# A hybrid decoder layer on one core: decay projection in four column groups, sample queries spread by DMA, softplus pieces on ScalarE

**Profiler page.** One profiled execution on the slowest core, in us unless ns is written; L12 is line 12 of the kernel. 1 busy time (PEld: TensorE's weight loads), 2 busy tenths in 40 slices (PEclk: granted clock), 3 DMA queues, 4 the chain that ended last, 5 costly groups with the idle time before them and its releaser, 6 DMA issues.

```text
span 2224.5 us, 23863 instructions
## 1 busy us (share of the span) xinstructions
PE 1648.8 (74%) x8104; PEld 769.9 (35%) x8104; DVE 1413.9 (64%) x2595; ACT 610.5 (27%) x1755; POOL 802.3 (36%) x909
## 2 busy tenths in 40 slices
PE   7999975889999377776966777365767555765559
PEld 5737631448556233333213433011212111211112
DVE  3587779898627757465464789556756556666452
ACT  2212211431111143343132222132242323232221
POOL 0122122233355133433434434343444444445330
PEclk9999977999999789898989988767888877867779
DMA  4366397788899399999999999999999999999990
GB/s 147 129 227 208 107 350 264 266 282 316 299 339 342 137 421 419 420 420 415 383 418 405 419 416 400 420 416 407 403 422 417 417 421 412 418 420 421 392 421 35
DMA packets 149547, 767.05 MB, mean 345 GB/s; under 512 B 20448, under 2 KB 22032, under 8 KB 81712
## 3 DMA queue, kind: packets, MB, share of 16 engines
q0 software_dynamic: 105632, 645.98, 72.4%
q1 hardware_dynamic: 43792, 119.54, 14.8%
HBM read 757.26 MB, written 5.56 MB: 343 GB/s over the span
## 4 chain that ended last, share of the span: by engine, by line
DMA 38%; PE 34%; DVE 13%; issue 5%; ACT 4%; POOL 4%; SPq 0%; DVEq 0%; POOLq 0%; ACTq 0%
DMA arena<-experts_in,arena 36%; PE bank L1984 8%; PE bank L1572 5%; DVE arena L154 5%; POOL arena L643 4%; PE bank L1626 3%; DVE arena L1516 3%; PE bank L1657 3%; DVE arena L1105 2%; DVE arena L1117 2%; PE bank L1907 2%; PE bank L1878 2%; PE bank L1967 2%; DMA arena<-cache_v_in 1%; ACT arena L154 1%
## 5 line engine op out<-in xcount | busy, mean ns | idle before, releaser
L1984 PE MATMUL bank<-arena 64*64 64x512 f32 x4096 | 655.5, 771 | 480.3 <-ACT arena L1047 466.2
L1516 DVE CUSTOM_DVE_ANT_0 arena<-arena 128x1024 f32<-128x1024 f32 x512 | 622.7, 1227 | 531.7 <-DMA arena<-experts_in,arena 529.3
L643 POOL DMA_INDIRECT arena<-experts_in,arena x512 | 585.8, 1144 | 844.1 <-PE bank L1984 695.1
L1984 PEld LDWEIGHTS bank<-arena 64*64 64x64 f32 x4096 | 161.2, 161 | 930.8 <-ACT arena L1047 687.3
L1038 ACT ACTIVATE arena<-arena 128x2 f32<-128x2 f32 x256 | 52.0, 203 | 930.0 <-DVE arena L1516 929.8
L612 POOL DMA_DIRECT2D arena<-cache_k_in x256 | 137.8, 538 | 438.9 <-DVE arena L1117 368.4
L1117 DVE TENSOR_TENSOR arena<-arena 128x1024 f32<-128x1024 f32 x128 | 156.4, 1223 | 28.5 <-ACT arena L154 17.6
L1105 DVE TENSOR_REDUCE arena<-arena 128x16 f32<-128x1024 f32 x128 | 155.1, 1214 | 0.0
L154 ACT ACTIVATE arena<-bank 128x512 f32<-128x512 f32 (+7 forms) x133 | 58.4, 449 | 323.5 <-PE bank L1572 116.1
L1572 PE MATMUL bank<-arena 128*128 128x260 f32 x512 | 122.0, 397 | 5.0 <-DVE arena L154 5.0
L1042 ACT ACTIVATE arena<-arena 128x1 f32<-128x1 f32 x512 | 122.8, 287 | 8.4
(11 more groups left out here) (98 smaller groups left out, 1606.1 us busy)
## 6 DMA issues: line engine op xcount, KB each, us to landing
arena<-cache_k_in POOLq DMA_DIRECT2D x256, 256.0 KB, 4.7
arena<-w_stream_in SPq DMA_DIRECT2D x120, 512.0 KB, 6.8
arena<-cache_v_in SPq DMA_DIRECT2D x128, 256.0 KB, 5.7
arena<-cache_v_in POOLq DMA_DIRECT2D x128, 256.0 KB, 5.9
arena<-experts_in,arena POOLq DMA_INDIRECT x520, 12.6
arena<-xT_in SPq DMA_DIRECT2D x2, 1040.0 KB, 6.4
arena<-x_rows_in SPq DMA_DIRECT2D x2, 1024.0 KB
arena<-arena SPq DMA_DIRECT2D x8, 256.0 KB, 6.5
```

The source lines that it names most:

```text
L643: pool.indirect_dma_start(gring[:, s, :], None, A["experts"], bass.IndirectOffsetOnAxis(ap=rows[:, i * RING_G + s:i * RING_G + s + 1], axi ...
L1516: last = V.tensor_tensor_reduce(gring[:, s, 0:D], gring[:, s, 0:D], x_rows, 1.0, 0.0, ALU.mult, ALU.add, dot[:, s:s + 1])
L1984: last = mm(bank[2 * r + c2][out, :], diag[rows, s], gring[rows, s, cols], start=start, stop=True, skip_group_check=True)
```

**Timings so far.**

- median of the runs: 2230.51 us
- profiled execution, its own time: 2226.2 us
- span of its trace: 2224.5 us
- TensorE, VectorE, ScalarE busy: 1648.8, 1413.9, 610.5 us
- chain that ended last, by engine: DMA 38%, PE 34%, DVE 13%, ACT 4%
- `w_stream_in` tile of 512 KB, issue to landing: 6.8 us
- `xT_in`, two transfers of 1040 KB, issue to landing: 6.4 us
- first product of cached keys on VectorE starts at: 88.68 us

**Computes.**

```python
xn = rmsnorm(h, norm1_g)                       # 512 prompt tokens and 8 samples, 1024 wide
qa, ka, va, qb, kb, vb, rb, ab, gza, gzb = split(xn @ w_in)      # ab: 16 columns
# stick-breaking attention, 8 heads of 64; samples read 4096 cached keys and values each
z = q . k / sqrt(64) + bias_h
log_beta = log_sigmoid(z);  log_keep = where(s < t, log_sigmoid(-z), 0)
w = where(s < t, exp(log_beta + later_sum(log_keep)), 0);  ya = w @ v
# gated linear attention; its decay has low rank
log_a = log_sigmoid(ab @ w_alpha + b_alpha) / 16
...
h += (sig(g_a) * ya @ w_up_a + sig(g_b) * yb @ w_up_b) @ w_o
h += peer(rmsnorm(h))                          # 128 experts of 16384 for each token, gathered rows
h += (p @ w_ple) * sigmoid(rmsnorm(h) @ w_ple_gate)
```

**Modification.** Three things. The 16-column projection `ab` accumulates eight K tiles in four groups of 32 PE columns (k mod 4), two tiles each; the second projection sums the four partial results over partitions, for which `w_alpha` is loaded at four places and the padded weights are zeroed first. The sample queries are transposed to 8 rows, written to DRAM, and read back to all 128 partitions (16 KB each). In attention ScalarE takes `Abs` and `Relu` of the scores from PSUM in place of `Identity`; the diagonal mask is added ahead of them, and VectorE is left with one addition of `Relu` and the logarithm.

```diff
+            sp.wait_ge(ab_clear, 2)
+            sp.dma_start(abw[:, :, 0:RANK], A["w_ab"]).then_inc(wab_landed, 16)
+            for g in range(4):
+                sp.dma_start(alw[32 * g:32 * g + RANK], A["w_alpha"]).then_inc(wab_landed, 16)
...
-            stream(8, 16)
+            stream(8, 9)
+            sp.wait_ge(qb_taken, 1)
+            sp.dma_start(scratch_q, q_rows).then_inc(qb_out, 16)
+            sp.wait_ge(qb_out, 16)
+            sp.dma_start(view("xT")[:, 0:NB * PAGE_ROW], scratch_q.rearrange("b c -> (b c)").partition_broadcast(P)).then_inc(qb_landed, 16)
+            stream(9, 16)
...
-            for b in range(NB):
-                act.wait_ge(qb_ready, b + 1)
-                c.also(A_, qbc[:, b], bank[6 + b % 2][:, :], ACT.Copy, signal=qb_taken)
+            act.wait_ge(qb_ready, 1)
+            c.also(A_, q_rows, bank[6][0:NB, :], ACT.Copy, signal=qb_taken)
...
             def head_logits(h):
+                logits, soft = head_area(h)
+                for out, function in ((soft, ACT.Abs), (logits, ACT.Relu)):
...
+                        c.also(A_, out[...], bank[Z_BANKS[h % 2][n]][:, 0:w], function, bias=bias_row[:, h:h + 1], signal=att_l)
...
-            dve.wait_ge(qb_taken, NB)
+            dve.wait_ge(qb_landed, 16)
...
-                dve.wait_ge(att_l, 4 * h + 3)
-                c.also(absolute, soft, logits, signal=att_r)
                 keys(1)
-                dve.wait_ge(att_l, 4 * h + 4)
-                c.also(V.scalar_tensor_tensor, out=soft, in0=logits, scalar=0.0, in1=soft, op0=ALU.max, op1=ALU.add)
-                c.settle()
-                far = ...; near = ...; keep = ...
-                c.also(V.tensor_tensor, far, far, keep, ALU.mult)
-                c.also(V.tensor_tensor, near, near, keep, ALU.mult, signal=att_sp)
+                dve.wait_ge(att_l, 7 * (h + 1))
+                c.also(V.tensor_tensor, soft, logits, soft, ALU.add, signal=att_sp)
...
                 for k in range(KD):
-                    last = mm(out, abw[:, k], xn[:, k, a:b], start=(k == 0), stop=(k == KD - 1))
+                    rows = slice(32 * (k % 4), 32 * (k % 4) + 32)
+                    last = mm(out[rows], abw[:, k], xn[:, k, a:b], start=(k < 4), stop=(k >= 4), skip_group_check=True)
...
-            for b in range(NB):
-                if b >= 2:
-                    pe.wait_ge(qb_taken, b - 1)
-                for m in range(4):
-                    last = mm(bank[6 + b % 2][:, m * P:m * P + P], qk[:, m, SEQ + b:SEQ + b + 1].to_broadcast([P, P]), ident,
-                              start=True, stop=True)
-                last.then_inc(qb_ready, 1)
+            for m in range(4):
+                last = tr(bank[6][0:NB, m * P:m * P + P], qk[:, m, SEQ:T], ident)
+            last.then_inc(qb_ready, 1)
...
             def head_scores(h):
...
+                        last = mm(bank[Z_BANKS[h % 2][j]][:, col:col + P], ident, cst("neg_mask"), start=False, stop=True, skip_group_check=True)
             def head_sums(h):
...
-                        last = mm(out[:, col:col + P], ident, cst("neg_mask"), start=False, stop=True, skip_group_check=True)
```

More of the change, by code:

```diff
@@ L207, in build @@
             ("xT", 8 * T), ("zs", 2048), ("part", 1024), ("prod", 2 * 2 * PAGE_ROW), ("kring", RING_K * PAGE_ROW),
-            ("vring", RING_V * PAGE_ROW), ("la", 2 * T), ("abT", T), ("pt", NB * PAGES), ("abw", KD * RANK), ("alw", 256),
+            ("vring", RING_V * PAGE_ROW), ("la", 2 * T), ("abT", T), ("pt", NB * PAGES), ("abw", KD * HP // 2), ("alw", 256),
             ("v_cols", 4 * NB), ("gsmall", 64), ("rowh", H)])
@@ L267, in build @@
         abw = view("abw").rearrange("p (k c) -> p k c", k=KD)
-        alw = view("alw")[0:RANK]
+        q_rows = view("part")[0:NB, 0:PAGE_ROW]
+        alw = view("alw")
         v_cols = view("v_cols").rearrange("p (m b) -> p m b", m=4)
@@ L341, in build @@
         scratch_g = nc.dram_tensor("scratch_gate", (NB, SEL), F32, kind="Internal").ap()
+        scratch_q = nc.dram_tensor("scratch_q", (NB, PAGE_ROW), F32, kind="Internal").ap()
         scratch_x = nc.dram_tensor("scratch_x", (NB, D), F32, kind="Internal").ap()
@@ L383, in build @@
         qksq, qkmean, qkstd, qk_done = sem("qksq"), sem("qkmean"), sem("qkstd"), sem("qk_done")
-        qb_ready, qb_taken = sem("qb_ready"), sem("qb_taken")
+        qb_ready, qb_taken, qb_out, qb_landed, ab_clear = (sem(n) for n in ("qb_ready", "qb_taken", "qb_out", "qb_landed", "ab_clear"))
         k_mul, k_sum = sem("k_mul"), sem("k_sum")
@@ L396, in build @@
             sem(n) for n in ("vb_ready", "vb_taken", "ss_ready", "so_ready", "ob_sq", "ob_mean", "ob_std", "yb_ready"))
-        z_ready, att_l, att_r, att_sp, acc_ready, att_w, y_ready, y_taken = (
-            sem(n) for n in ("z_ready", "att_l", "att_r", "att_sp", "acc_ready", "att_w", "y_ready", "y_taken"))
+        z_ready, att_l, att_sp, acc_ready, att_w, y_ready, y_taken = (
+            sem(n) for n in ("z_ready", "att_l", "att_sp", "acc_ready", "att_w", "y_ready", "y_taken"))
         v_masked, v_done, v_taken = sem("v_masked"), sem("v_done"), sem("v_taken")
@@ L470, in _ @@
             sp.dma_start(vecs[:, 0:N_VEC], A["vecs"]).then_inc(consts_landed, 16)
-            sp.dma_start(abw, A["w_ab"]).then_inc(wab_landed, 16)
-            sp.dma_start(alw, A["w_alpha"]).then_inc(wab_landed, 16)
+            sp.wait_ge(ab_clear, 2)
+            sp.dma_start(abw[:, :, 0:RANK], A["w_ab"]).then_inc(wab_landed, 16)
+            for g in range(4):
+                sp.dma_start(alw[32 * g:32 * g + RANK], A["w_alpha"]).then_inc(wab_landed, 16)
             sp.dma_start(bias_row, A["sb_bias"].partition_broadcast(P)).then_inc(wab_landed, 16)
@@ L607, in _ @@
             c = Steps(pool, pool_steps)
+            pool.memset(view("abw"), 0.0).then_inc(ab_clear, 1)
+            pool.memset(alw, 0.0).then_inc(ab_clear, 1)
             pool.dma_start(page_table[0:1, :], A["page_table"]).then_inc(table_landed, 16)
@@ L675, in take @@
                 elif kind == "ab":
-                    c.also(A_, abT[0:RANK, a:b], src[0:RANK], ACT.Copy, signal=proj_taken)
+                    c.also(A_, abT[:, a:b], src, ACT.Copy, signal=proj_taken)
                 elif kind == "qkb":
@@ L832, in head_logits @@
             def head_logits(h):
[L833 to L837, removed]
+                logits, soft = head_area(h)
+                for out, function in ((soft, ACT.Abs), (logits, ACT.Relu)):
+                    for n in range(3):
+                        w = 512 if n < 2 else 256
+                        if out is soft:
+                            act.wait_ge(z_ready, 3 * h + n + 1)
+                        c.also(A_, out[:, 512 * n:512 * n + w], bank[Z_BANKS[h % 2][n]][:, 0:w], function, bias=bias_row[:, h:h + 1], signal=att_l)
             def head_logs(h):
                 _, soft = head_area(h)
-                act.wait_ge(att_r, h + 1)
                 c.then(A_, soft, soft, ACT.Exp, scale=-1.0)
@@ L1155, in _ @@
             keys(9)
-            dve.wait_ge(wab_landed, 48)
+            dve.wait_ge(wab_landed, 96)
             laf = view("la")
@@ L1260, in _ @@
                 logits, soft = tmp[:, at:at + Z_COLS], tmp[:, at + Z_COLS:at + 2 * Z_COLS]
-                dve.wait_ge(att_l, 4 * h + 3)
-                c.also(absolute, soft, logits, signal=att_r)
                 keys(1)
-                dve.wait_ge(att_l, 4 * h + 4)
-                c.also(V.scalar_tensor_tensor, out=soft, in0=logits, scalar=0.0, in1=soft, op0=ALU.max, op1=ALU.add)
-                c.settle()
-                far = soft[:, 0:1024].rearrange("p (a c) -> p a c", a=2)[:, :, 0:P]
-                near = soft[:, 896:1152].rearrange("p (a c) -> p a c", a=2)
-                keep = cst("keep_mask").rearrange("p (a c) -> p a c", a=1).to_broadcast([P, 2, P])
-                c.also(V.tensor_tensor, far, far, keep, ALU.mult)
-                c.also(V.tensor_tensor, near, near, keep, ALU.mult, signal=att_sp)
+                dve.wait_ge(att_l, 7 * (h + 1))
+                c.also(V.tensor_tensor, soft, logits, soft, ALU.add, signal=att_sp)
                 if h == 4:
@@ L1583, in head_means @@
                 if j == 4:
-                    pe.wait_ge(qb_taken, NB)
+                    pe.wait_ge(qb_taken, 1)
                 sq = qa_sq[:, j % 2] if j < 4 else ob_tmp[:, (j - 4) % 3]
@@ L1595, in _ @@
             project(S_QB + 1)
-            pe.wait_ge(wab_landed, 48)
+            pe.wait_ge(wab_landed, 96)
             for a, b in HALVES:
-                out = item(made_items[0])[0:RANK, 0:HALF]
+                out = item(made_items[0])[:, 0:HALF]
                 made_items[0] += 1
                 for k in range(KD):
-                    last = mm(out, abw[:, k], xn[:, k, a:b], start=(k == 0), stop=(k == KD - 1))
+                    rows = slice(32 * (k % 4), 32 * (k % 4) + 32)
+                    last = mm(out[rows], abw[:, k], xn[:, k, a:b], start=(k < 4), stop=(k >= 4), skip_group_check=True)
```

(7 more changed lines are left out.)

**Outcome.** Run time went down by 1.0%.

The changed kernel takes 2206.99 us (median of four runs, 2203.8 to 2213.31) against 2230.55 us (median of four runs) before: a ratio of 0.9899, 95% interval 0.9884 to 0.9914, so about 22 us faster. The execution that was profiled took 2213.31 us, the slowest of the four, and the profiled one of before 2226.2 us, shorter than the four of its median (2227.83 to 2231.5 us). The two traces are therefore only 12.9 us apart in span, and are read for mechanisms and for stages, not for the sum.

What follows compares the result with a forecast made beforehand. The prediction took TensorE's chain to bound the front, and VectorE with its ScalarE waits to pace the first heads: 2230.5 - 9 - 11 = 2210.5 us, given as 2210 us, 2195 to 2226 in eight of ten cases.

Steps and rivals of the forecast that it cites:

- 9 us from the front: 73 to 88 us, TensorE's chain: shorter decay projection and sample queries, counted as 9 us saved.
- 11 us from attention: Attention heads: 11 of 19 us of removed VectorE work counted, including what the saved time gives the keys after the heads.
- the two places: The front's TensorE chain, 73 to 88 us, for 9 us, and the eight attention heads, for 11 us.
- the front's gain comes through to the end: The expert stage starts when the front of some 700 us has ended, so time saved on the front's chain comes through.
- 6.5 us for the queries: Front, sample queries of 7.52 us: four transposes should take about 1 us, saving 6.5 us.
- 4 us for the projection: Front, decay projection of 7.12 us: two thirds go, some 4 us, if the four column groups overlap; otherwise nothing.
- the feared risk: Front, 2 MB spread of queries: lands 15 us late, keys and weight tiles slip, 2236 us; slower had chance 0.08.
- the strongest way to a slower kernel: Late 2 MB landing plus a longer ScalarE step ahead of each softplus: 2236 us; slower had chance 0.08.
- 19 us less VectorE work: Attention: VectorE loses about 2.4 us a head, 19 us over eight heads.
- for each head VectorE loses 2.4 us: Attention: absolute value (1.49 us) and both masks (0.85 us) leave VectorE; a 1.49 us operation becomes a similar addition.
- waits between VectorE and ScalarE: Attention: VectorE and these waits pace the first heads, with TensorE, busy 47.9 and 43.4 of 50 us, close behind.
- Its matmuls stay the same in number.: Attention: TensorE, close behind as the limit, keeps the same number of matmuls; no time was counted for them.

**Why the prediction was right in its sum, and where its steps missed.**

The forecast was 2210 us (2195 to 2226), 9 us from the front and 11 us from attention; measured were 2206.99 us. The direction, the two places and the claim that the front's gain comes through to the end held. In attention the sum was near and the mechanism was not. The main causes of the outcome are two. TensorE's chain is 12.2 us shorter between 73 and 88 us: the decay projection takes 1.91 us in place of 7.12, the sample queries 0.53 in place of 7.52. And in attention the step from logits to exponential no longer goes through VectorE's queue: ScalarE had waited 30.3 us in eight heads for the absolute value, and no such wait is left.

**The front, forecast at 9 us.** With the column groups and the queries' way by DMA alone, attention as before, the kernel took 2215.98 us against 2228.51 us, ratio 0.9952 (0.9937 to 0.9968), or 10.7 us. The forecast took 6.5 us for the queries (7.0 measured) and 4 us for the projection (5.2 measured; the two thirds of 7.12 us that it named are 4.7 us), and counted 9 of these 10.5 us without saying why; a loss behind it did not show. Sixteen matmuls of 260 columns take 7.12 us one after another and 1.91 us in four column groups, a factor of 3.7. The Trainium skill, TensorEngine Tiling (Array Packing), Theoretical Speedup, gives up to 4 times for a small dimension of at most 32. The trace agrees, with 3.7 times.

**The spread of the queries over DMA, the feared risk.** The forecast put VectorE's first keys at 90 to 92 us and named a late landing as the strongest way to a slower kernel. The read of 2048 KB from one 16 KB piece landed 7.2 us after its issue, and VectorE began at 85.83 us, 2.85 us earlier than before. The risk was not there.

**Attention, forecast at 11 us of 19 us less VectorE work.** Between the kernel with the front's part alone and the whole change lie 9.0 us in medians and 11.8 us by the ratios, so the size came near, but by luck, from two errors that cancelled: the hand-over was worth more than was counted for the load, and the masks' move, counted as a gain, cost 5 to 6 us. The step that failed is the price: "for each head VectorE loses 2.4 us", of which 11 of 19 us were to count. The forecast did name waits between VectorE and ScalarE as what paces the first heads, but it priced them by VectorE's work. With the change's `Abs` and `Relu` on ScalarE, the masks left on VectorE, and about 1.6 us a head of idle VectorE work put back, VectorE was busy 107.92 of 111.37 us of the attention stage (111.44 of 126.36 us before), and the kernel took 2199.7 us, ratio 0.9862; without the idle work the ratio was 0.9874. The load counts for little: the heads, from the first one's sums to the last one's, took 105.3 us before, 88.5 us without the idle work and 91.2 us with it. What counts is an order of queues, and a row of the kernel before shows it, `exp` and `ln` on ScalarE from 380 to 520 us (busy us, mean ns, idle us before them and what ended it):

```profile
L154 ACT ACTIVATE arena<-arena 128x1280 f32<-128x1280 f32 x16 | 20.3, 1271 | 30.6 <-DVE arena L1069 30.3
```

Before, VectorE had to visit each head twice, with page work between and ahead of the visits. ScalarE's timeline of the kernel before has one such wait: its last eviction ends at 445 us, its exponential starts at 454.40 us:

```profile
444.45 0.60 ACT L154 ACTIVATE arena<-bank 128x512 f32<-128x512 f32 x1
454.40 2.57 ACT L154 ACTIVATE arena<-arena 128x1280 f32<-128x1280 f32 x2 [9.35 <-DVE arena L1069]
```

After, the exponential follows the eviction at once:

```profile
426.87 0.62 ACT L154 ACTIVATE arena<-bank 128x512 f32<-128x512 f32 x1
427.52 2.58 ACT L154 ACTIVATE arena<-arena 128x1280 f32<-128x1280 f32 x2
```

Most heads of before hid that wait: TensorE's sums then started 12.05 to 13.6 us apart. In two places, behind the first and behind the fifth head, they were 22.2 and 23.1 us apart (384.28 to 406.48, 444.82 to 467.95), since ScalarE's late exponential left TensorE idle for 3.8 and 6.6 us, and the value matmuls behind it ran at half the clock, 4.50 us in place of 2.35. The window view of the second, with a granted clock of 0.50, which is 1.2 of 2.4 GHz:

```profile
457.70:462.10 4.40, 4.40 (x8) 1.60 (x8) 4.23 (x6) 0.86 (x3) 0.98 (x2) 0.50 0.30 111
```

After, the same two distances are 16.8 and 15.3 us. Four of the others are 13.4 to 13.8 us each, 54.0 us together in place of 50.4: longer, not shorter.

**"Its matmuls stay the same in number."** True, and misleading: the forecast took equal number for equal cost. The mask tiles (128 rows) now stand between score tiles (64 rows), and a head's scores take 4.61 us in place of 2.35, its sums 4.53 in place of 5.43, in net 1.4 us more a head. With the masks left where they were and only the rest of the change made, the kernel took 2201.74 us, ratio 0.9874 (0.9858 to 0.9891); with all mask tiles of a head behind all its score tiles it took 2200.54 us, ratio 0.9874. Both stand 5 to 6 us under the change, though the intervals overlap with its own at the edge; the distance from one head's sums to the next shows it more clearly, 12.05 and 12.6 us against 13.4. The Trainium skill, TensorEngine Tiling (Array Packing), Key Properties, says that changing the tiling mode drains TensorE. The trace agrees that a change costs, 0.2 us each here. A stationary operand takes 0.19 us to load in the same rows, so the runs do not tell a drain from a load that is no longer hidden; that stays open.

So the attention part was worth about 14 to 17 us without the masks' move (0.9952 to 0.9874 in ratio, 2215.98 to 2201.74 us in medians) and gave 5 to 6 us of it back. With attention changed alone, masks moved too and the front as before, the time was 2221.18 us, ratio 0.9962.

**What stays open.** The profiled execution of the change took 15.1 us from the sums of its last head to its first gate tile, where the kernel before needs 10.2 us and the kernels with one half of the change 11.2 and 10.1 us. TensorE waits there four times for value pages, 2.3 us in all. What makes that wait come was not tried. Further on, part of attention's gain is given back: from the first output-projection matmul to the first gather the two kernels with attention as before take 175.7 and 176.5 us, the five with `Abs` and `Relu` on ScalarE 179.1 to 180.7 us. No run shows why.

**What to carry to other kernels.**

Before removing work from a busy engine, look for hand-overs through its queue: an operation of 1.5 us whose result another engine needs can cost 9 us when 7 us of other work stand ahead of it, and its move to the engine that needs the result is worth more than its duration. Price a moved matmul by its new neighbours as well as its size: tiles with 64 and 128 contraction rows should stand in blocks, not in turn. A narrow projection over a long contraction is a good case for column groups when the next matmul can sum the partial results over partitions.

**What the runs showed of the hardware.**

- Four column groups of 32 ran 16 fp32 matmuls of 260 columns in 1.91 us, 0.12 us each; the same 16 in one group took 7.12 us.
- Each change between a 64-row and a 128-row stationary operand cost TensorE 0.2 us (4.61 against 3.44 us a head, six changes apart).
- A read of 2 MB to 128 partitions, all from one 16 KB piece of DRAM, landed in 7.2 us, close to the 6.4 us of an ordinary transfer of 1040 KB.
- After 3.82 and 6.59 us without work TensorE's next eight records took 4.50 us at a granted clock of 0.50, in place of 2.35 us, so such a wait costs more than its length. The length alone does not tell whether this happens: ahead of the output projection 3.85 us without work were followed by eight records in 3.68 us (granted clock 1.00), and 3.93 us, in the kernel with the mask tiles in a block, by eight in 6.48 us (0.55).
